# Latent attention: how the key norms are summed, where the causal mask is added, and in which order scores and value products run

**Profiler page.** How to read it: one execution, slowest core, us unless ns; L and a number is a source line. 1 busy time by engine, 2 the same in 40 slices (tenths; PEclk the granted TensorE clock), 3 DMA queues, 4 the chain that set the end, 5 groups by cost and what they waited for, 6 DMA issues and landing times. The chain is left out here.

```text
span 2562.5 us, 45710 instructions
## 1 busy us (share of the span) xinstructions
PE 2378.8 (93%) x18536; PEld 2259.7 (88%) x18536; DVE 1955.9 (76%) x3455; ACT 1394.8 (54%) x2549; POOL 12.9 (1%) x20
## 2 busy tenths in 40 slices
PE   7899999988999999979998979999988999988998
PEld 6699999977999999969998879998788999867998
DVE  5477789754877897878898878896559889857884
ACT  6554555455455554646654556746553674434663
POOL 0000000000000000000000000000000000000000
PEclk8799999988999999989999999999989999989999
DMA  5033668831145688304566624583424458622552
GB/s 231 33 116 112 234 230 307 340 110 63 70 173 208 231 315 323 116 34 148 189 259 250 240 99 153 194 316 128 165 99 173 158 197 311 266 94 87 186 193 83
DMA packets 64226, 463.37 MB, mean 181 GB/s; under 512 B 7248, under 2 KB 7440, under 8 KB 8208
## 3 DMA queue, kind: packets, MB, share of 16 engines
q1 hardware_dynamic: 64016, 460.44, 48.3%
HBM read 459.37 MB, written 1.05 MB: 180 GB/s over the span
## 5 line engine op out<-in xcount | busy, mean ns | idle before, releaser
L730 PE MATMUL psum<-arena_rounded,upper_rounded 128*128 128x256 f32 (+2 forms) x5112 | 1446.1, 283 | 97.8 <-PEq L624 29.2
L731 PE MATMUL psum<-arena_rounded,upper_rounded 128*128 128x256 f32 (+2 forms) x5112 | 1434.2, 281 | 0.0
L732 PE MATMUL psum<-arena_rounded,ring_rounded 128*128 128x256 f32 (+2 forms) x5112 | 1433.4, 280 | 0.0
L730 PEld LDWEIGHTS psum<-arena_rounded,upper_rounded 128*128 128x128 f32 (+2 forms) x5112 | 976.5, 191 | 118.0 <-issue 66.1
L571 DVE TENSOR_TENSOR ring_rounded<-ring,upper_rounded 128x1024 fp32r<-128x1024 f32 (+4 forms) x958 | 839.4, 897 | 265.4 <-ACT upper_rounded L562 259.4
L562 ACT ACTIVATE upper_rounded<-ring 128x1024 fp32r<-128x1024 f32 (+4 forms) x958 | 751.7, 795 | 526.1 <-PE psum L732 434.0
L731 PEld LDWEIGHTS psum<-arena_rounded,upper_rounded 128*128 128x128 f32 (+2 forms) x5112 | 973.8, 190 | 0.7 <-issue 0.5
L732 PEld LDWEIGHTS psum<-arena_rounded,ring_rounded 128*128 128x128 f32 (+2 forms) x5112 | 973.7, 190 | 0.0
L586 DVE CUSTOM_DVE_ANT_0 ring<-ring,silu_c,cols 128x1024 f32<-128x1024 f32 x192 | 244.5, 1278 | 0.0
L2321 DVE SCALAR_TENSOR_TENSOR arena<-psum,cols,arena 128x255 f32<-128x255 f32 (+1 forms) x352 | 153.2, 477 | 64.8 <-ACT arena L2288 61.6
L2288 ACT ACTIVATE arena<-psum,cols 128x256 f32<-128x256 f32 x176 | 89.4, 561 | 76.2 <-PE psum L732 76.1
(11 more groups left out here) (500 smaller groups left out, 2383.2 us busy)
## 6 DMA issues: line engine op xcount, KB each, us to landing
ring<-stream_dram SPq DMA_DIRECT2D x434, 1024.0 KB, 4.9
const<-const_dram SPq DMA_DIRECT2D x1, 1540.0 KB, 14.8
x<-x_dram SPq DMA_DIRECT2D x1, 1024.0 KB, 5.0
out_dram<-x SPq DMA_DIRECT2D x4, 256.0 KB, 2.0
cols<-cols_dram SPq DMA_DIRECT2D x1, 974.0 KB, 11.6
silu_c<-c_dram SPq DMA_DIRECT2D x1, 512.0 KB, 15.6
const<-const_dram SPq DMA_DIRECT2D x1, 67.0 KB, 4.8
pos<-positions_dram SPq DMA_DIRECT2D x1, 64.0 KB, 6.0
```

What stands on the lines that cost most here:

```text
L730: pe.matmul(out, upper, x[0][:, b.k, :], start=(b.k == 0), stop=False)
L731: pe.matmul(out, upper, x[1][:, b.k, :], start=False, stop=False)
L732: ins = pe.matmul(out, lower, x[0][:, b.k, :], start=False, stop=(b.k == nk - 1))
```

**Old kernel.**

- median of 3 runs: 2567.63 us (2564.8 to 2576.34)
- the profiled execution's own time: 2564.33 us
- its span in the profile: 2562.5 us
- mean granted TensorE clock: 0.961
- TensorE matmul busy: 2378.8 us, 93%
- weight load busy: 2259.7 us, 88%
- VectorE busy: 1955.9 us, 76%
- ScalarE busy: 1394.8 us, 54%
- HBM over the span: 180 GB/s

**Computes.**

```python
# h: normed input, 256 x 1024; 8 heads; q and k have 64 plain + 32 rotary dimensions, v has 64
cq, ckv, k_pe = split(h @ w_in, [384, 256, 32])
q = rms_norm(cq, q_a_norm) @ wq_b                # 8 heads x 96
k_nope, v = split(rms_norm(ckv, kv_a_norm) @ wkv_b, [64, 64])
k = concat([k_nope, k_pe shared by all heads])   # 8 heads x 96
q = rope(rms_norm(q, q_norm)); k = rope(rms_norm(k, k_norm))   # norms over the 96 of a head
p = softmax(causal(q @ k.T * 96 ** -0.5))
o_a = (p @ v) @ mla_w_o
```

**Modification.** Six things are done in the two attention layers. The rotary squares are copied by ScalarE below every head's plain squares, so `k_squares` has 96 rows and the sums take one product of 512 columns for each pair of heads. The scores of groups 0 and 1 come ahead of the value products on TensorE, those of groups 2 and 3 behind them. The mask is added in PSUM by a product of the identity with the mask, so VectorE takes its maxima, and ScalarE its exponentials, straight from PSUM. Logarithm and exponential of the key norms alternate by pair. VectorE and ScalarE interleave maxima, value copies, exponentials and normalising in a new order. `load_roots` names the table of logarithm and exponential right after the one Silu.

```diff
--- before.py
+++ after.py
@@ -1001,6 +1001,7 @@
     def condition(act):
         act.wait_ge(c_loaded, 16)
         act.activation(chip.silu_c[:, :], chip.silu_c[:, :], ACT.Silu)
+        load_roots(act)
 
     def on_dve(dve):
         chain = Chain(dve, dve_chain)
@@ -1045,16 +1046,17 @@
 
     upper = chip.place(WORK + 1536, 5, T)
     k = chip.place(WORK + 4864, H_MLA, T)
+    k_squares = chip.place(WORK + 8960, H_MLA, T, rows=D_QK)
     pe_square = chip.place(WORK + 11008, T)
     pe_turned = chip.place(WORK + 16128, T)
-    return upper, k, pe_square, pe_turned
+    return upper, k, k_squares, pe_square, pe_turned
 
 
 def mla_latents(chip, st, l, x_ready, opening=None):
 
     h = chip.split(chip.place(H0, KD, T), chip.place(H0_LOW, KD, T))
     cq, ckv = latents(chip)
-    upper, key, pe_square, pe_turned = mla_places(chip)
+    upper, key, k_squares, pe_square, pe_turned = mla_places(chip)
     squares = chip.place(WORK + 6912, 5, T)
     rstd = chip.stat[:, 2 * T:4 * T]
     table = chip.place(WORK + 16384, T)
@@ -1095,6 +1097,8 @@
                 heads = slice(n * H_MLA // 2, (n + 1) * H_MLA // 2)
                 act.activation(key[both_rows, heads, :], over(chip.bank(1, T)[both_rows], H_MLA // 2), ACT.Identity)
             w.act(act, s["last"])
+            act.wait_ge(s["act_done"], 1)
+            act.activation(k_squares[pe_rows], over(pe_square[pe_rows], H_MLA), ACT.Identity)
 
         @block.vector
         def _(dve):
@@ -1153,10 +1157,9 @@
 
     w = chip.weights
     cq, ckv = latents(chip)
-    upper, k, pe_square, _ = mla_places(chip)
+    upper, k, k_squares, _, _ = mla_places(chip)
     q = chip.place(WORK + 2816, H_MLA, T)
     q_squares = chip.place(WORK + 6912, H_MLA, T, rows=D_QK)
-    k_squares = chip.place(WORK + 8960, H_MLA, T, rows=D_NOPE)
     v = chip.place(WORK + 11264, NT, H_MLA * D_V)
     rstd = chip.place(WORK + 15360, H_MLA, T)
     table = chip.place(WORK + 14336, T)
@@ -1170,9 +1173,10 @@
     square_scale = D_QK ** -0.5
 
     with fused(chip) as st:
-        table_ready, q_sums_ready, k_sums_ready, q_root_ready, k_root_ready, factor_ready, k_ready, v_ready = st.signals(
-            "table_ready", "q_sums_ready", "k_sums_ready", "q_root_ready", "k_root_ready", "factor_ready", "k_ready",
-            "v_ready")
+        table_ready, q_sums_ready, k_sums_ready, q_root_ready, k_log_ready, k_root_ready, factor_ready, k_ready, v_ready, \
+            scores_ready = st.signals(
+                "table_ready", "q_sums_ready", "k_sums_ready", "q_root_ready", "k_log_ready", "k_root_ready",
+                "factor_ready", "k_ready", "v_ready", "scores_ready")
 
         @st.block.gpsimd
         def _(pool):
@@ -1207,7 +1211,7 @@
                 for i in range(steps):
                     s["act_step"](act, i)
                     act.wait_ge(s["ready"], s["through"](i))
-                    act.activation(k_squares[:, i, :], banks(i)[0][0:D_NOPE], ACT.Square,
+                    act.activation(k_squares[0:D_NOPE, i, :], banks(i)[0][0:D_NOPE], ACT.Square,
                                    scale=square_scale).then_inc(s["act_done"], 1)
 
             @block.vector
@@ -1225,6 +1229,28 @@
         ks = project(chip, st, ("wk_b", l), 2, keys, x=chip.split(upper[:, 3:5, :], ckv), entry=after_queries)
 
 
+        heads_of = lambda g: range(per_group * g, per_group * (g + 1))
+        of_group = lambda g: slice(per_group * g, per_group * (g + 1))
+        ps0 = lambda g: chip.bank(2 * g, per_group * P).rearrange("p (h s) -> p h s", s=P)
+        ps1 = lambda g: chip.bank(2 * g + 1, per_group * T).rearrange("p (h s) -> p h s", s=T)
+
+        def scores(pe, g):
+
+            pe.wait_ge(k_ready, g + 1)
+            if g == 2:
+                pe.wait_ge(v_ready, 2)
+            if g == 3:
+                pe.wait_ge(q_root_ready, 1)
+                pe.wait_ge(ks["free"], 8)
+            ident, mask = chip.con("ident"), chip.con("causal_add")[:, P:2 * P]
+            for n, hd in enumerate(heads_of(g)):
+                first, second = ps0(g)[:, n, :], ps1(g)[:, n, :]
+                pe.matmul(first, q[:, hd, 0:P], k[:, hd, 0:P], start=True, stop=False, skip_group_check=True)
+                pe.matmul(first, ident, mask, start=False, stop=True, skip_group_check=True)
+                pe.matmul(second, q[:, hd, P:T], k[:, hd, :], start=True, stop=False, skip_group_check=True)
+                ins = pe.matmul(second[:, P:T], ident, mask, start=False, stop=True, skip_group_check=True)
+            ins.then_inc(scores_ready, 1)
+
         blocks = chip.groups["wv_b", l]
         v_end = blocks[-1].chunk.index
         k_parts = [slice(2 * n, 2 * n + 2) for n in range(4)]
@@ -1238,17 +1264,16 @@
             ones = chip.con("ones")
             for n, part in enumerate(k_parts):
                 pe.wait_ge(ks["act_done"], 2 * n + 2)
-                for hd in range(2):
-                    to = chip.bank(n, T, at=hd * T)
-                    pe.matmul(to, ones[0:D_NOPE, :], k_squares[:, 2 * n + hd, :], start=True, stop=False)
-                    ins = pe.matmul(to, ones[D_NOPE:D_QK, :], pe_square[D_NOPE:D_QK], start=False, stop=True)
-                ins.then_inc(k_sums_ready, 1)
+                pe.matmul(chip.bank(n), ones[0:D_QK, :], flat(k_squares[:, part, :]), start=True,
+                          stop=True).then_inc(k_sums_ready, 1)
             pe.wait_ge(ks["free"], 7)
             for tt in range(NT):
                 for hd in range(H_MLA):
                     ins = pe.matmul(chip.bank(6, 1, at=tt * H_MLA + hd), q_squares[:, hd, tt * P:(tt + 1) * P],
                                     ones[0:D_QK, 0:1], start=True, stop=True)
             ins.then_inc(q_sums_ready, 1)
+            for g in range(2):
+                scores(pe, g)
             for n, b in enumerate(blocks):
                 if n == 0 or blocks[n - 1].chunk is not b.chunk:
                     pe.wait_ge(w.lower_ready, b.chunk.order + 1)
@@ -1264,42 +1289,44 @@
         @st.block.scalar
         def _(act):
             w.act(act, v_end - 1)
-            for n, part in enumerate(k_parts):
+
+            def log_of(n):
                 act.wait_ge(k_sums_ready, n + 1)
-                act.activation(flat(rstd[:, part, :]), chip.bank(n), ACT.Ln,
-                               bias=chip.con(("eps", RMS_EPS))).then_inc(k_root_ready, 1)
+                act.activation(flat(rstd[:, k_parts[n], :]), chip.bank(n), ACT.Ln,
+                               bias=chip.con(("eps", RMS_EPS))).then_inc(k_log_ready, 1)
+
+            def root(n):
+                act.wait_ge(k_log_ready, n + 1)
+                act.activation(rstd[:, k_parts[n], :], rstd[:, k_parts[n], :], ACT.Exp, scale=-0.5).then_inc(k_root_ready, 1)
+
+            log_of(0)
+            log_of(1)
+            root(0)
+            log_of(2)
+            log_of(3)
+            root(1)
+            root(2)
+            root(3)
             act.wait_ge(q_sums_ready, 1)
             act.activation(factor, chip.bank(6, 16), ACT.Ln, bias=chip.con(("eps", RMS_EPS))).then_inc(q_root_ready, 1)
-            for n, part in enumerate(k_parts):
-                act.wait_ge(k_root_ready, n + 1)
-                act.activation(rstd[:, part, :], rstd[:, part, :], ACT.Exp, scale=-0.5).then_inc(k_root_ready, 1)
             act.wait_ge(q_root_ready, 1)
             act.activation(factor, factor, ACT.Exp, scale=-0.5).then_inc(q_root_ready, 1)
-            act.wait_ge(w.used, v_end + 1)
-            act.activation(v[:, 1, :], chip.bank(5), ACT.Identity).then_inc(v_ready, 1)
-            w.act(act, v_end)
 
         @st.block.vector
         def _(dve):
             w.dve(dve, v_end - 1)
             for n, part in enumerate(k_parts):
                 dve.wait_ge(ks["free"], 2 * n + 2)
-                dve.wait_ge(k_root_ready, 5 + n)
+                dve.wait_ge(k_root_ready, n + 1)
                 dve.tensor_tensor(k[:, part, :], k[:, part, :], rstd[:, part, :], ALU.mult).then_inc(k_ready, 1)
-            dve.wait_ge(w.used, v_end + 1)
-            dve.tensor_copy(v[:, 0, :], chip.bank(4)).then_inc(v_ready, 1)
             dve.wait_ge(q_root_ready, 2)
             dve.tensor_scalar(factor, factor, square_scale, None, ALU.mult).then_inc(factor_ready, 1)
 
 
-        scores_ready, masked, shifted, exps_ready, probs_ready, turned_ready, turned_copied, out_ready, upper_ready, \
+        shifted, exps_ready, probs_ready, turned_ready, turned_copied, out_ready, upper_ready, \
             lower_ready, dve_chain = st.signals(
-                "scores_ready", "masked", "shifted", "exps_ready", "probs_ready", "turned_ready", "turned_copied",
+                "shifted", "exps_ready", "probs_ready", "turned_ready", "turned_copied",
                 "out_ready", "o_upper_ready", "o_lower_ready", "dve_chain")
-        heads_of = lambda g: range(per_group * g, per_group * (g + 1))
-        of_group = lambda g: slice(per_group * g, per_group * (g + 1))
```

(65 more changed lines are left out.)

**After the run.** Change in run time: -1.4%.

The changed kernel takes 2533.96 us (median of 4 runs, 2526.48 to 2537.56) against 2568.21 us on the same chip: ratio 0.9863, 95% interval 0.9838 to 0.9888, about 34 to 35 us or 1.4% faster.

The account below looks back on a forecast made before the run. TensorE's sequence was taken to bound the attention stage of both layers, with ScalarE and VectorE ending the softmax waits. Per layer 9 + 3 - 1 = 11 us, 22 us in two, from 2567.6 us: 2546 us, range 2534 to 2557.

Parts of the forecast that it names:

- the size of the key sums and their clock: Key sums on TensorE: four 512-column products take 4.2 to 8 us instead of 13.46, winning 5.5 to 9 us a layer.
- the 3.5 us given: Query sums on TensorE, behind the key sums: up to 3.5 us more go if they still run at full clock.
- Order and mask: Attention softmax: scores first and mask products on TensorE win 3 us a layer at its end, not 5.5 at its head.
- The expectation behind it: Softmax with scores first: ScalarE waits for the value products before its second group; no separate size given.
- the 4 us of the forecast: Softmax head: with scores first, the first exponential starts about 4 us after the query sums.
- The charge for the copy of the squares: ScalarE ahead of the queries: copying 2048 elements takes about 1.9 us, mostly in slack; 1 us a layer charged.
- The way named for a gain of nothing: Attention: clock stays 1.2 GHz, mask products delay value products, copy holds up queries' weight splits; 2568 us, same 0.13.

**Why the forecast was right in direction and too small.**

**The main cause of the gain is the key sums**, the products by ones that sum the squares of the keys. Over 96 rows they take 3.44 us a layer instead of 13.4 us, and the query sums behind them 4.56 us instead of 6.85 us: 12.2 us a layer, 24.5 us of the 34.1 us that the traces show in the two attention layers. Alone in the kernel before, the 96-row sums gave a ratio of 0.9911 (0.9883 to 0.9940) to it. The changed kernel has 0.9863; with its key sums put back in two parts it had 0.9978 (0.9952 to 1.0004), so hardly any gain.

**Step that failed: the size of the key sums and their clock.** The forecast put four products of 512 columns at 1.05 us each at 2.4 GHz and 2.0 us at 1.2 GHz, took a value between the two clocks, and counted 9 us a layer for key and query sums together. Measured were 0.86 us a product, all four at 2.4 GHz, and 12.2 us a layer: 3.2 us a layer or 6.5 us in all too little. The key sums alone won 10.0 and 9.9 us, above the 5.5 to 9 us that were given for them; the query sums won 2.3 us, within the 3.5 us given. Two things went into the shortfall, of which the first is worth about 0.8 us a layer (4 × 0.19 us) and the clock the rest:

- *The estimate fits the old form, not the new one.* The old sums alternated between 64 and 32 rows. The forecast doesn't say from what 1.05 us was worked out, but with 512 columns and still two parts a product took just that, 1.05 us, and 2.00 us at 1.2 GHz. Over 96 rows throughout it took 0.86 us. With 256 columns it was 0.62 us alternating and 0.43 us over 96 rows, one head at a time. So 0.19 us a product, at either width, went to the change of rows, and none to the number of products. Nor is it a price of 64 rows as such: later in the kernel before (2251 us), 256 columns over 64 rows one after the other take 0.85 us at 1.2 GHz, against 1.15 us alternating. That agrees with the Trainium skill, "TensorEngine Tiling (Array Packing)", section "Key Properties", which says that a change of tiling mode drains TensorE; the 0.19 us are of these runs.
- *The clock was taken for a middle value, but the new key sums had ended before it fell.* In the first layer of the kernel before, the clock fell to 1.2 GHz 5.9 us after the key sums began, inside them, and stayed there for 20.5 us, through the rest of them, the query sums and the value products (17.1 us in the second layer). In the changed kernel it fell 5.8 us after they began too, but by then they had ended 2.4 us before, and it was back after 6.8 us, 4.6 us into the scores. With the two-part sums put back, the clock again stayed low for 20.5 and 23.9 us. Why it falls there isn't settled: it fell in every kernel that was run, with TensorE busy throughout.

**Order and mask: the term was right on average, its parts weren't.** The forecast counted 3 us a layer at the end of the softmax. From the query sums to the output product the layers won 5.0 and 1.5 us, 3.2 us on average. The average fits in part by luck, as the two layers show. The expectation behind it, that ScalarE then waits for the value products, held: it waited 1.61 us for them right after its first group; but the first exponential came 5.97 us after the query sums, not the 4 us of the forecast. With the value products put back ahead of the scores, the first exponential came 2.8 us later after the query sums, and the output product 1.1 us later. With the mask put back on VectorE the stretch changed by 0.3 us on average, and the kernel took 0.9869 of the time before. Something else changed with it: with the mask on VectorE the clock fell to 1.2 GHz a second time in the softmax, for 6.8 and 10.2 us, as it did in both other kernels that add the mask there (6.8 us or more a layer), and in none of the five with mask products on TensorE. So the 0.3 us is the sum of three things: the time of the mask products on TensorE, the two passes that VectorE is spared, and a clock that stays at 2.4 GHz. They weren't measured apart. With only the key sums changed, the stretch from the query sums took 33.9 us, with all changed 31.15 us. Of these 2.75 us a layer the order explains 1.1 us and the mask 0.3 us; the rest, 1.3 us, lies in the pairing of logarithm and exponential, the order of VectorE's work or how they act together, and wasn't tried apart. That layer 1 won 3.5 us more than layer 2 here comes from its old stretch alone, of which more ran at 1.2 GHz: the value products took 5.27 us against 4.18 us, and during exponentials, transposes and output the clock was at 1.2 GHz for 10.2 us against 6.8 us. Layer 1 also had a table load of 1.28 us ahead of the exponentials of the norms, but the keys were ready at 92.8 us, before TensorE came to the scores at 93.08 us without a wait, so the load held nothing up.

**Step that was left out: the table loads.** `load_roots` after the Silu wasn't in the sum at all. ScalarE's table loads in the first layer, before and then after (the rest are of lines that both have):

```profile
38.97 1.28 ACT L1087 ACT_TABLE_LOAD   x1
41.44 1.28 ACT L1089 ACT_TABLE_LOAD   x1
69.17 1.28 ACT L1269 ACT_TABLE_LOAD   x1
88.28 1.28 ACT L1275 ACT_TABLE_LOAD   x1
```

```profile
32.77 1.28 ACT L785 ACT_TABLE_LOAD   x1
```

Four loads became one. The load between the logarithm and the exponential of the latents' norm lay on the path: TensorE's wait ahead of the query projection is 1.28 us longer with it, in layer 1 alone. The key sums of layer 1 began at 67.51 and 67.78 us in the two kernels without the named table, and between 63.4 and 66.4 us in the six with it, at 64.40 us in the changed one. Only 1.28 us of that is shown to be the load's. Of the 3.1 us by which they began earlier in the changed kernel, 2.0 us were there before that wait began and 1.1 us came in a query projection of 15.8 us against 16.9 us; how much of these is the change's stays open, as the first weights also landed earlier (their split began at 26.67 us before and 25.50 us after) and the clock fell at another moment. The Trainium skill, "ScalarE: Activation LUTs", section "What ACT_TABLE_LOAD costs", has about 1283 ns for the load, which the trace bears out (1.28 us), and 2.66 us with the drain behind it; here the wait that followed grew by 1.28 us only, so the measurement decides.

**The charge for the copy of the squares was right.** 1 us a layer was charged for 2048 elements on ScalarE ahead of the queries. The copy takes 1.91 us, and TensorE's wait ahead of the query projection is 9.31 us with it and 8.02 us without it, in both layers when no table load is in the way: 1.29 us. It is not in slack, since the queries' stage begins only when every engine has ended the one before. In layer 1 it and the missing table load cancel: 9.30 us before, 9.31 us after. In layer 2 the query projection behind it took 15.8 us against 17.0 us, so that the key sums began no later for it; whether the one follows from the other isn't shown, since that length varied from 15.4 to 17.0 us among the kernels with the copy and without it.

**The sum.** Forecast 11 us a layer, 22 us. Measured from the start of the key sums: 17.3 and 13.7 us, and 3.1 us ahead of them in layer 1. The 96-row sums alone in the kernel before won 14.5 and 11.0 us of the 17.3 and 13.7 us. The way named for a gain of nothing, a clock that stays low through the shorter stretch, did not happen: it was at 1.2 GHz for 6.8 us a layer.

**What to carry to other kernels.**

Where a sum or a product alternates between row ranges of the array, fill the smaller range into the same operand and use one product: here that halved the columns and dropped 0.19 us from each product, for a copy of 1.9 us a layer of which 1.3 us showed. Take the duration of a product from one of the same form: a row of an alternating sequence holds the cost of alternating. Shortening the work ahead of a fall of the clock can win more than the work taken out, since it then ends before the fall and what follows runs less of its time at 1.2 GHz (here the query sums, 2.3 us a layer, untouched by the change); and a gain at the head of a pipelined softmax (2.8 us) is not the gain at its end (1.1 us).

**What the runs showed of the hardware that was not expected.**

- A plain fp32 product of 512 columns takes 0.86 us at 2.4 GHz over 96 rows, and 1.05 us over 64 or 32 rows when the two alternate (2.00 us at 1.2 GHz); with 256 columns it is 0.43 and 0.62 us. Over 64 rows one after the other 256 columns take 0.85 us at 1.2 GHz, against 1.15 us alternating.
- TensorE's clock fell to 1.2 GHz while TensorE was busy all the time, 5.5 to 6.2 us after the key sums began in all kernels with 96-row sums and 3.1 to 6.1 us after it in those with two parts.
- In the softmax the clock fell to 1.2 GHz again in the three kernels that add the mask on VectorE (6.8 to 10.2 us a layer), and in neither layer of the five that add it by products on TensorE.
- A table load of 1.28 us between a logarithm and an exponential lengthened TensorE's wait by 1.28 us, and nothing more.
